# Splitting a slab of weights on GpSimd in eight operations of a quarter of the columns instead of two of all

### What does this kernel compute?

```python
# first block
z = rmsnorm(h, g_mix) @ w_in            # w_in, 18 slabs
h = h + concat([ya, yb, yc]) @ w_out    # w_out
h = h + peer(rmsnorm(h, g_ffn), ...)    # q = n @ w_q, top-k, rows of expert_u and expert_v
gate = sigmoid(rmsnorm(h, g_ple) @ w_pg)
h = h + (p @ w_pe) * gate               # "ple_a" (w_pg and w_pe)
...
# second block
def s5_mixer(h, w_in, ..., w_glu):
    u = h @ w_in                        # "ssm_in"
    ...
    val, gate = jnp.split(g @ w_glu, 2, axis=-1)          # "glu"
    return val * jax.nn.sigmoid(gate)

def conv_ffn(h, w_up, conv_w, conv_b, w_down):            # twice: up0, down0, up1, down1
    up = h @ w_up
    ...
    return (jax.nn.gelu(g) * val) @ w_down
# diff_attention: k, v, q and the output: w_k, w_v, attn_q, attn_o; then ple0 and ple1 as ple_a
```

### Which lines change?

Each of the two operations of a slab becomes four, one for each quarter of the columns. The order stays: all of the f16 part, a drain, all of the remainder, a drain and the signal. Buffers, waits and signals are as before.

```diff
--- before.py
+++ after.py
@@ -1905,9 +1905,14 @@
                     po.wait_ge(w_full[s % NSLOT], r * 16 + 16 * full(s))
                     if not (isinstance(r, int) and s - NSPLIT < FIRST):
                         po.wait_ge(w_used, r * NSLOT + used(s - NSPLIT + 1))
-                    po.tensor_tensor(wsp[:, slot, 0, 0:w], src, one.broadcast_to([P, w]), ALU.mult)
+                    quarter = w // 4
+                    for at in range(0, w, quarter):
+                        piece = slice(at, at + quarter)
+                        po.tensor_tensor(wsp[:, slot, 0, piece], src[:, piece], one.broadcast_to([P, quarter]), ALU.mult)
                     po.drain()
-                    po.tensor_tensor(low(wsp[:, slot, 1, 0:w]), src, wsp[:, slot, 0, 0:w], ALU.subtract)
+                    for at in range(0, w, quarter):
+                        piece = slice(at, at + quarter)
+                        po.tensor_tensor(low(wsp[:, slot, 1, piece]), src[:, piece], wsp[:, slot, 0, piece], ALU.subtract)
                     po.drain().then_inc(split_done, 1)
 
                 straight = n if s0 % NSLOT or n % NSLOT else NSLOT if s0 - NSPLIT < FIRST else 0
```

### What did one profiled run look like?

How to read it: one execution, slowest core, us unless ns; L and a number is a source line. 1 busy time by engine, 2 the same in 40 slices (tenths; PEclk the granted TensorE clock), 3 DMA queues, 4 the chain that set the end, 5 groups by cost and what they waited for, 6 DMA issues and landing times. The chain is left out here.

```text
span 3540.4 us, 33845 instructions
## 1 busy us (share of the span) xinstructions
PE 2875.6 (81%) x9708; PEld 1298.8 (37%) x9708; DVE 2385.4 (67%) x3990; ACT 678.2 (19%) x1524; POOL 1711.1 (48%) x1030
## 2 busy tenths in 40 slices
PE   5647788888888888877556777799979998799997
PEld 2213333333333333333214663344433444344442
DVE  4957776767777776677788454677469655767545
ACT  0011222222222222222002221122001233012100
POOL 4503443444444444444226436588755610477774
PEclk9858999999999999999777568899988987899998
DMA  2201999999999999999312003233222200123331
GB/s 102 75 0 55 415 405 419 398 412 389 417 402 404 411 403 391 395 419 393 134 61 60 19 24 101 71 104 105 98 80 92 90 24 1 54 83 101 104 104 54
DMA packets 131214, 696.27 MB, mean 197 GB/s; under 512 B 29660, under 2 KB 30973, under 8 KB 64926
## 3 DMA queue, kind: packets, MB, share of 16 engines
q0 software_dynamic: 73728, 536.90, 37.1%
q1 hardware_dynamic: 57374, 158.12, 13.4%
HBM read 687.11 MB, written 7.86 MB: 196 GB/s over the span
## 5 line engine op out<-in xcount | busy, mean ns | idle before, releaser
L571 PE MATMUL bank<-R,Z 128*128 128x512 f32 x2048 | 1008.0, 640 | 244.3 <-ACT Z L961 223.9
L458 PE MATMUL bank<-R 128*128 128x512 f16 (+1 forms) x4608 | 1062.6, 392 | 159.4 <-DVE R L1242 88.4
L1936 POOL DMA_INDIRECT R<-expert_uv_dram,idx x512 | 577.1, 1127 | 799.3 <-PE bank L571 740.3
L1908 POOL TENSOR_TENSOR R<-wring,beat 128x1024 f16<-128x1024 f32 (+2 forms) x226 | 472.7, 2091 | 879.4 <-PE bank L458 734.6
L458 PEld LDWEIGHTS bank<-R 128*128 128x128 f16 (+1 forms) x4608 | 449.6, 100 | 780.1 <-issue 182.5
L1473 DVE SCALAR_TENSOR_TENSOR R<-R 128x1024 f32<-128x1024 f32 x512 | 619.3, 1223 | 167.9 <-DMA R<-expert_uv_dram,idx 145.9
L571 PEld LDWEIGHTS bank<-R,Z 128*128 128x128 f32 x2048 | 399.4, 203 | 822.8 <-issue 519.8
L1910 POOL TENSOR_TENSOR R<-wring,R 128x1024 bf16<-128x1024 f32 (+2 forms) x226 | 549.1, 2430 | 40.5 <-issue 8.6
L961 ACT ACTIVATE Z<-consts,R 128x128 f32<-128x128 f32 x512 | 178.1, 395 | 471.3 <-DVE R L1485 460.4
L458 PE MATMUL bank<-Z,R 128*128 128x512 f16 (+1 forms) x1056 | 232.7, 384 | 11.2 <-ACTq L338 11.2
L458 PEld LDWEIGHTS bank<-Z,R 128*128 128x128 f16 (+1 forms) x1056 | 104.3, 99 | 139.7 <-issue 18.1
(11 more groups left out here) (269 smaller groups left out, 2644.8 us busy)
## 6 DMA issues: line engine op xcount, KB each, us to landing
wring<-up_dram SPq DMA_DIRECT2D x88, 512.0 KB, 3.4
wring<-down_dram SPq DMA_DIRECT2D x32, 704.0 KB, 4.2
wring<-ple_dram SPq DMA_DIRECT2D x16, 640.0 KB, 3.8
wring<-w_in_dram SPq DMA_DIRECT2D x18, 512.0 KB, 3.5
Z<-w_q_dram SPq DMA_DIRECT2D x16, 512.0 KB, 8.1
R<-expert_uv_dram,idx POOLq DMA_INDIRECT x512
wring<-glu_dram SPq DMA_DIRECT2D x16, 512.0 KB, 3.5
wring<-ple_a_dram SPq DMA_DIRECT2D x8, 640.0 KB, 5.5
```

What stands on the lines that cost most here:

```text
L458: mm = pe.matmul(bank[:, :], low(w) if i else w, low(v) if j else v, start=(start and k == 0 and p == 0), stop=(stop and k == n - 1 and p ...
L571: mm = pe.matmul(banks[2 * par + c][:, :], diag[:, k % 4, :], pairs[:, slot, 1, c * SEQ:(c + 1) * SEQ], start=(k == 0), stop=(k == TOPK - 1))
L1908: po.tensor_tensor(wsp[:, slot, 0, 0:w], src, one.broadcast_to([P, w]), ALU.mult)
L1936: po.indirect_dma_start(pairs[:, slot, :, :].rearrange("p a b -> p (a b)"), None, A["expert_uv"], bass.IndirectOffsetOnAxis(idx[:, n % 2, ...
```

### How fast was the old version?

| What | Value |
|---|---|
| median of three runs | 3540.37 us |
| profiled execution | 3542.57 us, its span 3540.4 us |
| TensorE (PE) busy | 2875.6 us (81%) |
| VectorE (DVE) busy | 2385.4 us (67%) |
| GpSimd (POOL) busy | 1711.1 us (48%) |
| split, f16 conversion (L1908) | 226 operations, 472.7 us |
| split, bf16 remainder (L1910) | 226 operations, 549.1 us |
| TensorE idle before the products of L458, until VectorE's L1242 | 88.4 us |
| mean granted clock of TensorE | 0.886 |

### What was predicted before the run?

The prediction took the TensorE-GpSimd loop, paced by TensorE with about 0.1 us of room, as the bound: 3,540 + 150 + 15 - 20, about 3,685 us, 8 times in 10 between 3,600 and 3,770 us.

### Did it help?

The kernel now needs 3.7% more time.

The changed kernel takes 3669.97 us (median of four runs, 3663.92 to 3673.98 us) against 3539.85 us; the ratio is 1.0368, 95% interval 1.035 to 1.0386. The forecast of 3,685 us was 15 us too high.

A forecast was written before the change was run, and what follows sets the result against it.

The forecast's parts named there:

- The closed loop with almost no room: GpSimd's split and TensorE's products, 1,024-column slabs: a 5.18 us turn, 0.65 of GpSimd's 0.76 us idle being signal passage.
- The cost of a start: Each added GpSimd operation costs 0.18 us whatever its columns; six per slab make 1.1 us.
- The room: Slack in the loop for a slab of 1,024 columns: about 0.1 us, leaving 1.0 us per slab to pay.
- VectorE's earlier turns in the middle of a stage: VectorE getting in between short operations mid-stage makes GpSimd wait instead; no time was added for it.
- The gain between stages: VectorE's shorter waits shorten passages between stages, where TensorE waits 88 us for the input split: 20 us back.
- 150 slabs that pay: Of 170 slabs of 1,024 columns, 150 pay 1.0 us each, 150 us; stage starts and low clock hide some.
- 15 us for the slabs of 1,408 and 1,280 columns: Slabs of 1,408 columns lose about 0.2 us each; with the 24 ple slabs, perhaps 15 us together.

### Why the forecast held, and which of its terms were off

The main cause: TensorE and GpSimd run as a closed loop in the layers with slabs of 1,024 columns. In the up layers a turn took 5.18 us, and GpSimd had between nothing and 0.4 us of room in it (4.16 to 4.53 us of work and 0.65 us of signals). The change adds 0.86 us to its work on each slab through six more operations. Where VectorE works beside it, in every second slab of these layers, its turns between the short operations now cost 0.9 us (3.44 or 3.50 us for the remainder instead of 2.55 us), where they had cost 0.3 to 0.4 us. GpSimd then sets the pace: TensorE's idle time for the split slab rose from 43.5 us to 201.4 us, and the kernel from 3539.85 us to 3669.97 us. In a pair of kernels whose VectorE operations in the two up layers got a PSUM input (and left out the product that they compute), the change still cost 88.4 us (3632.65 us against 3544.26 us); the other 41.7 us of the 130.1 us are VectorE's turns in those layers. Of the 88.4 us, 42.6 us lie in the up layers and are the price of the starts, with VectorE's turns out of the way; how the rest divides between starts and VectorE's turns in the other layers was not measured.

The total came out close partly by luck: one term was too large, another had no price, and they made up for each other.

- **The closed loop with almost no room: right.** The forecast took 0.65 us of GpSimd's idle time as the passage of two signals that can't be spent. After the change GpSimd is idle for just that, 0.65 us, before slab after slab. With TensorE let in when half of the remainder was there, the idle time before a slab in the up layers went to 0.25 us for every second slab and to 0.31 to 0.66 us for the others, and the kernel took 3641.62 us, 28 us less than with the change alone.
- **The cost of a start: right in kind, too large.** The forecast had 0.18 us from the times for 1,024 and 1,408 columns; measured are 0.14 us. Operations of 64 and 832 columns instead of four of 256 gave the same 5.02 us per undisturbed slab, so it is a cost per operation. Six of them are 0.86 us a slab and not 1.1 us.
- **The room: too small.** The forecast counted 0.1 us in every slab. That is about right for the slabs that VectorE disturbed (4.43 or 4.53 us of work); an undisturbed one had 5.18 - 4.16 - 0.65 = 0.37 us. Starts alone, with VectorE's operations given a PSUM input, lengthen the turn in the up layers to 5.71 us on average, 0.5 us more, and not 1.0 us.
- **VectorE's earlier turns in the middle of a stage: named, but given no price.** The forecast said that they make GpSimd wait and added nothing for it; this is the term that was missing. It is 0.43 us per slab in the up layers (6.14 us against 5.71 us without the turns). Oversized starts and an unpriced second cost made up for each other: 1.0 us per slab was forecast, and 0.96 us came there.
- **The gain between stages: 20 us forecast, 7 us there.** TensorE's idle time until VectorE's split of the input fell from 88.4 us to 81.2 us. The first slabs are split while VectorE normalises. At the start of the first up layer two of its operations were held up by 3.4 us in all (2.22 us and 2.60 us long); now eight of them are, by 0.25 to 0.40 us each and 2.5 us in all, and the eight tiles of the input are done only 0.9 us sooner.
- **150 slabs that pay: wrong about which.** The 18 slabs of w_in lost the most per slab (a median turn of 8.6 us against 5.38 us) and cost the kernel nothing, because VectorE's convolution beside them was what the stage waited for, and its last tap started 13.8 us earlier. By the start of the layer after the peer stage (ple_a) the changed kernel was 4.5 us ahead. The 16 slabs of the attention's query and value layers had room: a turn of 6.04 us before, 6.05 us after. That makes at least 34 slabs that cost nothing, where the forecast had left out 20.
- **15 us for the slabs of 1,408 and 1,280 columns: the sum about right, its reason not.** From GpSimd's first slab of a layer to that of the next, or to the end, these five layers grew by 17.5 us together. The forecast had the starts alone overrun the turn by 0.2 us in the down layers. There an undisturbed slab now takes 6.39 us and 0.65 us of signals, within the 7.12 us of a turn; only the slabs with VectorE beside them overran it (7.87 us), and they make the loss.

The Trainium skill, in "Perfetto Trace Analysis", section "GPSIMD Engine Instruction", advises taking GpSimd's times from the spacing of starts and not from the reported durations. The trace agrees: a quarter is reported with at least 0.605 us, and four of them together take 2.32 us, 0.57 us from start to start; four times 0.605 us would have put 0.18 us on a start.

### What carries over to other kernels?

Before an operation is cut up, look at the loop that it belongs to: if the engine that waits for it and the one that it waits for turn in a time near its own busy time plus the signals, all that added operations (here 0.14 us each) take beyond the room is paid in full. What a second engine gains from the shorter waits counts only where that engine ends the stage: VectorE got 282 us of busy time back, and the kernel got slower. Where two engines hold each other up, moving or resizing the operations moves the waits and doesn't remove them, while one PSUM input on VectorE's side removed them here, in a kernel that left out the product.

### What did the runs show of the hardware?

- VectorE's operation with both inputs in SBUF waits for the running GpSimd operation and ends about half a microsecond after it (1.80 to 2.1 us instead of 0.69 us), and GpSimd's next operation waits for VectorE's in turn: 0.27 us for the remainder in one piece (2.40 us instead of 2.13 us), 0.95 us for three turns between its quarters (3.50 us instead of 2.55 us). With one input from PSUM the same 128x512 operation took 0.69 us in the middle of GpSimd's, and GpSimd's four operations stayed at 2.56 us. The Trainium skill says so in "SBUF — State Buffer", section "Who interferes with whom": VectorE's instructions with two SBUF inputs contend with GpSimd's reads; those with at most one don't, outside the modes that use two ports. The traces agree for these tensor_tensor operations; the cast, with one SBUF input, was held up as well (1.72 us beside a wide operation, 0.43 us alone), and the page names casts among the operations that can enter such a mode.
- I had not expected the price to be independent of the width: with one wide operation in each part, the disturbed remainder took 3.50 us, just as with four equal ones. It looks as if GpSimd pays for the number of boundaries at which VectorE has something waiting; no run varied that number alone.
- A drain with a signal in the middle of GpSimd's work costs 0.2 us per slab (5.24 us against 5.02 us), as much as one and a half starts.
